# A transformer block pair on one core: order of the opening loads, and mean squares from token-major copies

**Trace summary.** How to read it: one execution, slowest core, us unless ns; L and a number is a source line. 1 busy time by engine, 2 the same in 40 slices (tenths; PEclk the granted TensorE clock), 3 DMA queues, 4 the chain that set the end, 5 groups by cost and what they waited for, 6 DMA issues and landing times. The chain is left out here.

```text
span 1321.9 us, 22874 instructions
## 1 busy us (share of the span) xinstructions
PE 1217.1 (92%) x8638; PEld 1096.3 (83%) x8638; DVE 808.8 (61%) x1607; ACT 583.6 (44%) x1066; POOL 79.8 (6%) x87
## 2 busy tenths in 40 slices
PE   4999999988997998999999988999999989998985
PEld 4998899988997997988898877788777779887775
DVE  3865645558986755565565534555566666675754
ACT  4664444453222242434343434555554545554543
POOL 0410000002231000000000000000000000001000
PEclk9999999999998899999999989999999989889998
DMA  5554444433322452478876751122111124312110
GB/s 219 179 189 136 138 158 144 144 125 115 128 81 81 159 180 80 144 271 302 286 263 223 254 203 49 64 75 69 49 51 61 54 74 144 112 65 80 65 49 32
DMA packets 48397, 175.04 MB, mean 132 GB/s; under 512 B 5376, under 2 KB 6016, under 8 KB 47776
## 3 DMA queue, kind: packets, MB, share of 16 engines
q1 hardware_dynamic: 47664, 169.77, 37.9%
q0 software_dynamic: 624, 3.80, 0.8%
HBM read 172.50 MB, written 1.05 MB: 131 GB/s over the span
## 5 line engine op out<-in xcount | busy, mean ns | idle before, releaser
L1658 DVE TENSOR_TENSOR w_lo<-w_raw,w_hi 128x1024 fp32r<-128x1024 f32 (+1 forms) x272 | 331.0, 1223 | 221.7 <-ACT w_hi L1461 183.3
L1461 ACT CAST w_hi<-w_raw 128x1024 fp32r<-128x1024 f32 (+1 forms) x272 | 275.1, 1035 | 94.3 <-PE lin L1171 51.9
L1169 PE MATMUL lin<-XH,w_hi 128*128 128x256 f32 x448 | 130.3, 291 | 2.1 <-DVE w_lo L1658 2.1
L1170 PE MATMUL lin<-XL,w_hi 128*128 128x256 f32 x448 | 128.3, 286 | 0.0
L1171 PE MATMUL lin<-XH,w_lo 128*128 128x256 f32 x448 | 128.1, 286 | 0.0
L1169 PE MATMUL lin<-NH,w_hi 128*128 128x256 f32 x416 | 120.4, 290 | 1.3 <-DVE NL L1792 1.3
L1170 PE MATMUL lin<-NL,w_hi 128*128 128x256 f32 x416 | 117.6, 283 | 0.0
L1171 PE MATMUL lin<-NH,w_lo 128*128 128x256 f32 x416 | 117.6, 283 | 0.0
L1591 ACT ACTIVATE probs<-score,stat 128x512 f32<-128x512 f32 (+1 forms) x88 | 53.0, 607 | 115.2 <-DVE stat L1913 85.7
L1397 POOL TENSOR_TENSOR ms<-ms,mhalf 128x4 f32<-128x4 f32 (+1 forms) x26 | 29.3, 1126 | 1060.7 <-DVE ms L1774 1060.7
L1169 PEld LDWEIGHTS lin<-XH,w_hi 128*128 128x128 f32 x448 | 87.4, 195 | 5.1 <-issue 5.0
(11 more groups left out here) (370 smaller groups left out, 3170.4 us busy)
## 6 DMA issues: line engine op xcount, KB each, us to landing
w_raw<-in_ada SPq DMA_DIRECT2D x48, 512.0 KB, 5.5
w_raw<-in_w_out SPq DMA_DIRECT2D x32, 512.0 KB, 3.3
w_raw<-in_gate SPq DMA_DIRECT2D x22, 512.0 KB, 6.3
w_raw<-in_up SPq DMA_DIRECT2D x22, 512.0 KB, 3.6
w_raw<-in_ffn_out SPq DMA_DIRECT2D x16, 512.0 KB, 3.8
w_raw<-in_q SPq DMA_DIRECT2D x16, 512.0 KB, 3.5
w_raw<-in_z SPq DMA_DIRECT2D x16, 512.0 KB, 3.3
w_raw<-in_k SPq DMA_DIRECT2D x10, 512.0 KB, 3.3
```

Source lines behind the costliest of these rows:

```text
L1169: nc.tensor.matmul(bank[:, 0:W], wh, moving(H, kk), start=first, stop=False)
L1170: nc.tensor.matmul(bank[:, 0:W], wh, moving(L, kk), start=False, stop=False)
L1461: scal.copy(w_hi[:, i % HL, 0:n], raw[:, tile["i"] % RAW, 0:n]).then_inc(w_hi_ready, 1)
L1658: vec.tensor_sub(w_lo[:, i % HL, 0:n], raw[:, tile["i"] % RAW, 0:n], w_hi[:, i % HL, 0:n].bitcast(F32)).then_inc(w_lo_ready, 1)
```

**Timings so far.**

| what | value |
|---|---|
| time, median of 3 executions | 1321.84 us (1320.05 to 1322.95) |
| span of the profiled execution (the page gives no other time for it) | 1321.9 us |
| TensorE (PE) busy | 1217.1 us, 92% |
| VectorE (DVE) busy | 808.8 us, 61% |
| ScalarE (ACT) busy | 583.6 us, 44% |
| GpSimd (POOL) busy | 79.8 us, 6% |
| mean granted TensorE clock | 0.969 |
| moved by DMA | 175.04 MB, mean 132 GB/s |

**Computes.**

```python
def rmsnorm(x, g):
    y = xf * lax.rsqrt(jnp.mean(xf * xf, axis=-1, keepdims=True) + EPS)
    return (y * g.astype(jnp.float32)).astype(x.dtype)

ang = pos.astype(jnp.float32)[:, None, :, None] * inv_freq     # rope: cos(ang), sin(ang)

xn = rmsnorm(h, norm_mix_g[l])
q_a, k_a, v_a, q_b, f_b, i_b, og_b, g_a, g_b = split_cols(xn @ w_in[l])
...
h = h + memory_cross_attention(rmsnorm(h, norm_x_g[l]), rmsnorm(mem, norm_mem_g[l]), wq_x[l], wkv_x[l], wo_x[l])
...
lam = jnp.exp(jnp.sum(lp[0] * lp[1])) - jnp.exp(jnp.sum(lp[2] * lp[3])) + lam_init   # second block
hc = rms_norm(ctx, pre_g) ...                                                        # second block's context
```

**Modification.** The load order on SyncE's queue becomes: columns, weight tile 0, x in four pieces with a semaphore each, weight tile 1, a token-major copy of x (1 MB), the other weights. Positions, identity, ones and the causal mask go to GpSimd's queue, the masks `hmask` to a later place on it. Token-major copies of memory and context (1 MB each) are loaded too. The mean squares of x, memory and context are taken from these copies by two ScalarE operations of 128x1024 with an accumulated output (`tsq`), without TensorE. The rotary angles are computed for cosine and sine in shared operations on 512 columns. The lambda and lower-bound part of `setup` becomes a step `bounds` inside `v_a`. While x is multiplied by its gain only one weight tile is split ahead (`look`).

```diff
-        for k in range(DT):
-            sq_step(NX, k, xT[:, k, :])
+            steps[-1][1]["look"] = 1
+        tok_step(NX, x_tok_in, x_tok, x_junk)
+        rt_step(NX)
 ...
         for t in range(8):
             lin_step("q_a", t, DT, True, XW, T, ("act", Q))
             if t == 0:
-                rt_step(NX)
                 steps.append(("setup", {}))
 ...
+            elif t == 2:                       # in v_a
+                steps.append(("bounds", {}))
+            elif t == 4:
+                tok_step(NM, mem_tok_in, mem_tok, mem_junk)
+                rt_step(NM)
 ...
         for t in range(8):
             lin_step("br_attn", t, DT, True, br_ops, T, ("gate_a", None))
-            sq_step(NM, t, memT[:, t, :], after="mem")
 ...
-            if 4 <= t < 4 + DT:
-                sq_step(NP[1], t - 4, XC[:, t - 4, :], DT, "ctx", "late")
-            elif t == 4 + DT:
+            if t == 4:
+                tok_step(NP[1], ctx_tok_in, ctx_tok, ctx_junk)
                 rt_step(NP[1])
 ...
         def _(sp):
             sp.dma_start(cols[:, :], dram["cols"]).then_inc(cols_in, 16)
-            sp.dma_start(xT[:, :, :], dram["xT"]).then_inc(x_in, 16)
-            for name, dst in (("positions", rot[:, 0, 0:T].bitcast(I32)), ("ident", ident[:, :]),
-                              ("ones", ones[:, :]), ("causal", causal[:, :]), ("hmask", hmask[:, :, :])):
-                sp.dma_start(dst, dram[name]).then_inc(const_in, 16)
 ...
-            for tile in tiles:
+            load(tiles[0])
+            for j in range(DT // 2):
+                sp.dma_start(xT[:, 2 * j:2 * j + 2, :], dram["xT"][:, 2 * j:2 * j + 2, :]).then_inc(x_in[j], 16)
+            load(tiles[1])
+            sp.dma_start(x_tok[:, :, :], dram["x_tok"]).then_inc(x_tok_in, 16)
+            for tile in tiles[2:]:
                 load(tile)
 ...
         def _(pool):
+            pool.dma_start(rot[:, 0, 0:T].bitcast(I32), dram["positions"]).then_inc(pos_in, 16)
+            for name, dst in (("ident", ident[:, :]), ("ones", ones[:, :]), ("causal", causal[:, :])):
+                pool.dma_start(dst, dram[name]).then_inc(const_in, 16)
 ...
                 if kind == "load_mem":
+                    pool.dma_start(mem_tok[:, :, :], dram["mem_tok"]).then_inc(mem_tok_in, 16)
                     pool.dma_start(memT[:, :, :], dram["memT"]).then_inc(mem_in, 16)
+                    pool.dma_start(hmask[:, :, :], dram["hmask"]).then_inc(hmask_in, 16)
 ...
+            def tsq(s):                        # ScalarE
+                act.wait_ge(s["landed"], 16)
+                n = s["N"]["n"]
+                for tt in range(2):
+                    ins = scal.activation(s["junk"][:, tt, :], s["src"][:, tt, :], ACT.Square, accum_out=ms[:, n, tt:tt + 1])
+                ins.then_inc(tok_ready, 1)
 ...
             def setup(s):                      # VectorE
-                dve.wait_ge(const_in, 80)
+                dve.wait_ge(pos_in, 16)
+                ang, turns = rot[:, 1, 0:T], probs[:, 0, :].rearrange("p (j t) -> p j t", j=2)
+                chain(vec.tensor_copy(cs1[:, 0, :], rot[:, 0, 0:T].bitcast(I32)))
+                chain(vec.tensor_scalar(ang, cs1[:, 0, :], col("invfreq"), None, ALU.mult))
+                vec.tensor_scalar(turns[:, 0, :], ang, 1 / TWO_PI, 0.25, ALU.mult, ALU.add)
+                chain(vec.tensor_scalar(turns[:, 1, :], ang, 1 / TWO_PI, 0.0, ALU.mult, ALU.add))
+                chain(vec.tensor_scalar(turns, turns, ROUND, -ROUND, ALU.add, ALU.add))
+                both = ang.unsqueeze(1).broadcast_to([P, 2, T])
+                chain(vec.scalar_tensor_tensor(cs1[:, :, :], turns, -PI_A, both, ALU.mult, ALU.add))
+                chain(vec.scalar_tensor_tensor(cs1[:, :, :], turns, -PI_B, cs1[:, :, :], ALU.mult, ALU.add))
+                chain(vec.scalar_tensor_tensor(cs1[:, :, :], turns, -PI_C, cs1[:, :, :], ALU.mult, ALU.add))
+                chain(vec.tensor_scalar(cs1[:, 0, :], cs1[:, 0, :], math.pi / 2, None, ALU.add))
+                vec.tensor_scalar(cs1[:, :, :], cs1[:, :, :], PI_F, -PI_F, ALU.min, ALU.max).then_inc(tables, 1)
 ...
-                    split(pos + LOOK - 1, stream)
+                    split(pos + s.get("look", LOOK - 1), stream)
```

More of the change, by code:

```diff
@@ L113, in program @@
         xT = slab("xT", 0, [DT, T])
+        x_tok, x_junk = slab("x_tok", 5, [2, D]), slab("x_junk", 4, [2, D])
+        mem_tok, mem_junk = slab("mem_tok", 6, [2, D]), slab("mem_junk", 7, [2, D])
+        ctx_tok, ctx_junk = slab("ctx_tok", 4, [2, D]), slab("ctx_junk", 13, [2, D])
         XH, XL = slab("XH", 1, [DT, T], F32R), slab("XL", 2, [DT, T], F32R)
@@ L171, in program @@
         pool_const = sem("pool_const")
-        const_in, x_in, mem_in, x_again, ctx_in, tab_in = (sem(n) for n in
-                                                            ("const_in", "x_in", "mem_in", "x_again", "ctx_in", "tab_in"))
+        const_in, mem_in, x_again, ctx_in, tab_in = (sem(n) for n in
+                                                     ("const_in", "mem_in", "x_again", "ctx_in", "tab_in"))
+        x_in = [sem(f"x_in{i}") for i in range(DT // 2)]
+        pos_in, hmask_in = sem("pos_in"), sem("hmask_in")
+        x_tok_in, mem_tok_in, ctx_tok_in = sem("x_tok_in"), sem("mem_tok_in"), sem("ctx_tok_in")
+        tok_ready = sem("tok_ready")
         tables = sem("tables")
@@ L309, in sq_step, with tok_step @@
             steps.append(("sqa", s))
+        def tok_step(N, landed, src, junk):
+            N["tok"] = n_tok[0] = n_tok[0] + 1
+            steps.append(("tsq", {"N": N, "landed": landed, "src": src, "junk": junk}))
         def rt_step(N):
@@ L351, in program @@
         lin_sq = [None]
-        n_sq2, own_late = [0], []
+        n_sq2, n_tok, own_late = [0], [0], []
         n_norm, n_sq, n_bc, n_op, n_hi, n_u, n_res, n_gate, n_half = ([0] for _ in range(9))
@@ L432, in program @@
         pvs = []
-        NX = new_norm(D, T)
+        NX, NM = new_norm(D, T), new_norm(D, T)
         ops = []
@@ L525, in program @@
         steps.append(("hprep", {}))
-        NM = new_norm(D, T)
         br_ops = operand(AH, AL)
@@ L540, in program @@
                 o_gates = gate_piece(og[:, :, :], "silu")
-        rt_step(NM)
         g_br_attn = stage_last["br_attn"]
@@ L1025, in source_ready @@
         def source_ready(eng, after, first):
-            if after is None:
-                eng.wait_ge(x_in, 16)
-            elif after == "mem":
+            if after == "mem":
                 eng.wait_ge(mem_in, 16)
@@ L1103, in _, with bounds @@
             seen_op = []
-            def setup(s):
+            def bounds(s):
+                pe.wait_ge(const_in, 48)
                 pe.wait_ge(tables, 2)
-                pe.wait_ge(ms_ready, 1)
+                pe.wait_ge(rstd_ready, 1)
                 nc.tensor.matmul(sum_bank[:, 0:2], ones[0:64, :], lamt[0:64, 0:2], start=True, stop=True)\
@@ L1264, in sq @@
                         pe.wait_ge(exped, unit_gq)
-                    pe.wait_ge(const_in, 80)
                     if s["n_rt"]:
@@ L1280, in bc @@
                 if s["r"] == 0:
+                    pe.wait_ge(const_in, 48)
+                elif s["r"] == 1:
                     pe.wait_ge(tables_act, 2)
@@ L1374, in hvalues @@
                         last.then_inc(hg_pv, 1)
-            do = {"setup": setup, "lin": linear, "begin": begin, "sq": sq, "sqmm": sq, "bc": bc, "score_mm": score, "transp": transp,
+            do = {"bounds": bounds, "lin": linear, "begin": begin, "sq": sq, "sqmm": sq, "bc": bc, "score_mm": score, "transp": transp,
                   "values": values, "hform": hform, "hvalues": hvalues, "adamm": adamm, "adaturn": adaturn}
@@ L1406, in _ @@
                 if kind == "load_mem":
-                    pool.wait_ge(sq_ready, DT)
                     pool.wait_ge(op_ready, DT)
+                    pool.dma_start(mem_tok[:, :, :], dram["mem_tok"]).then_inc(mem_tok_in, 16)
                     pool.dma_start(memT[:, :, :], dram["memT"]).then_inc(mem_in, 16)
+                    pool.dma_start(hmask[:, :, :], dram["hmask"]).then_inc(hmask_in, 16)
                 if kind == "hform" and s["r"] == 0:
@@ L1430, in _ @@
                     pool.dma_start(XC[:, :, :], dram["ctxT"]).then_inc(ctx_in, 16)
+                    pool.dma_start(ctx_tok[:, :, :], dram["ctx_tok"]).then_inc(ctx_tok_in, 16)
                 if kind == "hform" and s["r"] >= 2:
@@ L1555, in gain @@
             def gain(s):
-                act.wait_ge(cols_in, 16)
-                source_ready(act, "mem" if s["gain"] == "norm_mem" else s["after"], s["k"] == 0)
+                if s["gain"] == "norm_mix":
+                    act.wait_ge(cols_in, 16)
+                    act.wait_ge(x_in[s["k"] // 2], 16)
+                else:
+                    source_ready(act, "mem" if s["gain"] == "norm_mem" else s["after"], s["k"] == 0)
                 if s["pos"]:
@@ L1614, in hvalues @@
                         .then_inc(hg_out, 1)
```

(21 more changed lines are left out.)

**After the run.** Change in run time: -1.6%.

| what | changed kernel |
|---|---|
| time, median of 4 executions | 1301.11 us (1300.50 to 1304.83) |
| the kernel before, 4 executions | 1322.39 us (1320.05 to 1325.58) |
| ratio | 0.9835, 95% interval 0.9816 to 0.9853 |
| profiled execution | 1300.5 us by its own time, 1298.7 us of span |
| TensorE, VectorE, ScalarE, GpSimd busy | 1201.7, 809.8, 581.4, 83.7 us |

The kernel is 21.3 us faster by the medians, 19.4 to 24.3 by the interval. The spans of the two profiled executions lie 23.2 us apart.

What follows compares the result with a forecast made beforehand. The prediction took TensorE as nearly always busy after the opening, so an earlier opening reaches the end. Gains of 12.5 (opening) + 6 (sums) - 1 (waits), about 17.5 us, gave 1304 us, range 1298 to 1311.

Steps and rivals of the forecast that it cites:

- the two large terms: Whole kernel: 12.5 us gained in the opening and 6 us from memory's and context's sums of squares leaving TensorE.
- First product 14.5 us earlier: Opening: first cast at 5.5 us, first remainder and x parts by 8.5, products from there instead of 23.07.
- VectorE does not follow: Opening: VectorE follows the earlier start only partly, TensorE waits again in the first eight tiles; 12.5 us taken as gain.
- the fourth weight remainder: Opening, VectorE: this remainder starts near 22 us instead of 33.69, 11.7 us earlier, after squares, third remainder and angles.
- The stop of 2.2 us at 28 us goes, and most of the slow clock behind it: Opening, TensorE: the stop for the tables disappears, with most of the following half-clock stretch, some 1.7 us.
- Memory's and context's sums, 6 us: Busy TensorE: 16 groups of sums at most 0.51 us each leave it, about 0.4 of each counting, 6 us.
- A microsecond given back elsewhere: Whole kernel: lesser waits give back 1 us of the gain.
- the 3 MB of added loads: Transfers: the added loads take some 8 us of transfer time, off the path.
- The drained weight stream that would bring 1325 us: Rival: token loads and lambda-table stops drain weights, TensorE idles, its clock falls; about 1325 us; chance of slower 0.03.

**Why the prediction was right.**

The time was forecast at 1304 us, in a range of 1298 to 1311, and measured at 1301.11. The mechanism was right, and the two large terms were right within 2.2 us, one too high, one too low; that the sum came out so near (17.5 forecast, 17.6 in the traces) is luck. The main cause of the gain is the opening: with the new load order, the token-major squares of x and the shared angles alone the kernel took 1312.8 us against 1323.9 for the kernel before in the same comparison, a ratio of 0.9908 (0.9882 to 0.9934), and the traces put 10.3 us into it.

- **First product 14.5 us earlier.** Measured 14.3 (8.78 against 23.07 us). The estimate from the bytes ahead of the first cast and the rate of the loads was good: a cast at 4.93 us where 5.5 was forecast.
- **VectorE does not follow, so that only part of this stays.** Right, and it is what made the forecast hold. It was put at 12.5 us kept, 0.8 above the 11.7 that its own chain gave and with no reason for the 0.8; 10.3 were kept. The step that was mis-sized is the fourth weight remainder, forecast to start at 22 us. It started at 25.00. The forecast followed VectorE alone: squares, third remainder, 5 us of angles (4.6 measured). It left out that ScalarE goes through the same list in order: the fourth tile's cast stood behind the sine, and the sine behind the angles, 1.7 us of idle VectorE. And the squares ended at 16.5 instead of 14.7, because the token-major x was there for ScalarE at 14.29 and not near 12.5. That makes the fourth remainder 8.7 us earlier than before, and not 11.7. More than 8.7 was kept because the forecast stopped one step too soon: in the kernel before, VectorE idled another 0.69, 0.54 and 1.53 us behind its fourth remainder, for TensorE's broadcast of the norm, a cast and GpSimd's halves, and in the changed kernel these waits are gone, so that the sixth remainder is 11.3 us earlier.
- **The stop of 2.2 us at 28 us goes, and most of the slow clock behind it.** Wrong as told: the stop of 2.2 us went, but one of 4.36 us came before the fourth tile, with half clock for 6.8 us where it had been 3.4. Yet this stop cost nothing by itself. With the fourth tile split ahead of the angles it vanished, came back as stops of 2.97 and 1.86 us before the next two tiles, and the sixth tile began at 34.35 instead of 34.58 us; that kernel took 1303.6 us, a ratio of 0.9846 as against 0.9835. It had as much half clock, 6.8 us, so that what the slow clock costs is not shown by it; in the changed kernel TensorE began the sixth tile 0.4 us after the remainder was ready, and up to there the stop and the slow clock together cost no more.
- **Memory's and context's sums, 6 us.** Measured 4.5 and 2.8 in the traces. With only these two moved to token-major copies the kernel took 1317.2 us, a ratio of 0.9947 (0.9929 to 0.9965), 7.0 us. The matmuls themselves were sized well (16 sums of 0.37 us, 5.9). Missing was that TensorE had also stood 2.2 us in the branch projection for ScalarE's squares, of which 0.9 came back as waits for remainders.
- **A microsecond given back elsewhere.** In the opening 11.0 us (45.60 against 34.58 at the sixth tile) become 10.3 by 103 us; behind that nothing was given back. Of the 3 MB of added loads, said to be off the path, those of memory and context delayed nothing that shows; the megabyte of x was on it: ScalarE stood 1.46 us for it.
- **The drained weight stream that would bring 1325 us** did not come, although the idle TensorE and the falling clock in it did.

The parts make 10.3 + 4.5 + 2.8 = 17.6 us, the forecast's 17.5 by other shares, and the medians show 21.3. What is left, 3.7 us with an interval from 1.8 to 6.7, is not shown to be the change's. In the profiled executions it is three stretches of 3.4 us at half clock in the kernel before that the changed kernel's execution doesn't have. Executions of one kernel differ by such stretches: of the kernel before, one with a mean granted clock of 0.971 took 1319.8 us and one with 0.964 took 1328.8. The two at 833 and 946 us were present, at the same work, in the profiled executions of all six experiments, also in the one that differs from the changed kernel only in where one tile is split; the one at 447 came back in one of the six. Why the changed kernel's execution lacked them stays open. A comparison at equal clock leaves less over: of the executions with a mean granted clock of 0.971, two of the kernel before had spans of 1318.0 and 1318.7 us and two of the changed kernel 1298.7 and 1299.7, 18.3 to 20.0 us apart. These are the windows at those two places, of the changed kernel first and then of the one with the fourth tile split ahead of the angles (length, five engines, granted clock, DMA share, GB/s):

```profile
811.00:816.00 5.00, 5.00 (x18) 3.19 (x19) 3.20 (x9) 2.31 (x7) 0.00 (x0) 1.00 0.00 0
...
922.00:927.00 5.00, 5.00 (x25) 3.71 (x25) 3.51 (x9) 2.27 (x4) 0.00 (x0) 1.00 0.22 69
```

```profile
811.00:816.00 5.00, 5.00 (x12) 3.10 (x13) 3.20 (x9) 2.31 (x7) 0.00 (x0) 0.72 0.00 0
923.00:928.00 5.00, 5.00 (x19) 3.20 (x18) 2.87 (x8) 2.91 (x7) 0.00 (x0) 0.78 0.12 19
```

The clock column reads 1.00 twice in the first pair and less in the second, at the same work.

As far as these experiments show, what sets the opening is the sum of serial work ahead of the first seven weight tiles, on engines that walk one list in order, and not the first product. The start of the sixth remainder and the gain at 103 us move together, 0.9 or 1.0 us apart in three of the four; in the last TensorE also ran at half clock for 3.4 us from 35:

| kernel | first product | sixth remainder starts | earlier than before | gain at 103 us |
|---|---|---|---|---|
| before | 23.07 | 44.03 | | |
| changed | 8.78 | 32.73 | 11.3 | 10.3 |
| x by sums on TensorE again | 20.7 | 37.76 | 6.3 | 5.4 |
| angles ahead of the squares | 9.0 | 35.30 | 8.7 | 7.8 |
| fourth tile split ahead of the angles | 8.8 | 32.79 | 11.2 | 9.0 |

With the first product 11.9 us later (x's mean squares by sums on TensorE again; 1309.9 us), only 4.9 were lost by 103; with it hardly moved (the angles ahead of the squares; 1307.6 us), 2.5 were lost. And a remainder taken out of its turn changes nothing: with the sixth tile split ahead of the rotations, its remainder was ready 4.7 us earlier, the seventh started at 35.74 as against 35.86, TensorE stood 3.04 us before it, and 9.0 us were left at 103.

**What to carry to other kernels.**

An early start is worth what the slowest chain behind it lets through: follow each engine's list in order up to the point from which the bounding engine runs without a gap, ScalarE's too, and take the gain there and not at the first instruction. A stop in the timeline is not a cost until something shows that the engine could have been further later on; here one of 4.4 us cost nothing, since splitting a tile earlier only moved it. Small matmuls and the waits for their inputs on a busy TensorE can be priced from the timeline, and those that another engine can take over in its slack come off nearly in full.

**What the runs showed of the hardware.**

- A square with an accumulated output over 128x1024 took 1.05 us on ScalarE and a separate instruction of 0.19 us to read the sum; two of each replace eight squares of 0.41 us. The table load ahead of the sine took 1.28 us. The Trainium skill's page "ScalarE: Activation LUTs", section "What ACT_TABLE_LOAD costs", states 1283 ns for it, and the trace agrees. In the changed kernel the load was hidden behind the wait for the angles.
- The clock did not fall alike after like stops. Before its matmuls of 811 us TensorE stood 1.77 us in the changed kernel and 1.78 us in the one with the fourth tile split ahead of the angles, at the same work; in the first the granted clock stayed at 1.00, in the second it fell to 0.50 for 3.4 us. In the opening a stop of 2.1 us near 28 us was followed by 3.4 us at half clock in the kernel before, and one of 1.6 us by a clock of 1.00 in the kernel with only memory and context changed; there the two did not come to the stop alike, for matmuls were already 0.12 us apart in the first and still 0.21 in the second.
- A clock column of 1.00 doesn't prove a full clock at the start of a trace. In all eight traces the first products ran 0.21 us apart under a column of 1.00, and the pace went to 0.12 between 12.2 and 30.3 us.
- VectorE's remainder of 128x1024 took 1.22 to 1.23 us in most places, and 1.41 to 1.43 us for several in the stretch where GpSimd was copying halves for the rotations; what lengthens it wasn't isolated.
